# Sums of the expert outputs at the head of the next layer, behind the layer barrier, tile by tile with the x stage

## The edit

- The loop pass no longer ends with the sums. SP issues the y loads of the first four tiles, the next layer's parameter rows and its first `w_in` block, and then reports its end; DVE reports its end without sums. Behind the barrier the next pass begins with the sums: DVE adds tile i+2 and then evacuates tile i's transpose. After the last layer the sums and the stores run behind the last barrier. The y buffers move to SBUF places that the x stage doesn't use.
- DVE no longer scales x; ACT does (`scale_x`).
- PE starts the LRU products of the first 512 tokens after four tiles and puts one group of eight between the turns of the later tiles. Their order is now by token half first.
- x is awaited in quarters in place of halves, and the first layer's rows and `w_in` blocks are issued ahead of the loop.
- The last norms ahead of the output projection, of the last differential head and of MLA, go from POOL (a power of -0.5) to ACT (square root) and DVE (reciprocal), and `yl_lo` is computed later.
- The signal of the gate logits moves to another semaphore, whose later counts rise by one.

```diff
@@ SP @@
+            load_rows(0)
+            load_in(0, 0)
+            load_in(1, 0)
             with sp.Fori(0, DEPTH) as l:
                 new_layer(sp, l)
-                sp.dma_start(rows, ...).then_inc(s_row, 16)
-                load_in(0)
-                load_in(1)
+                with sp.If(l > 0):
+                    for i in range(NYG, T):
+                        sp.wait_ge(c_x, i - NYG + 1)
+                        load_y(i)
+                    load_in(1, l)
+                    sp.wait_ge(c_x, T)
...
                 sp.wait_ge(y_done, 1)
-                for i in range(T):
-                    if i >= NYG:
-                        sp.wait_ge(c_x, i - NYG + 1)
-                    for k in range(2):
-                        row = k * SEQ + i * P
-                        sp.dma_start(yg[i % NYG][k], yd[row:row + P, :]).then_inc(s_yg[i % NYG], 16)
-                with sp.If(l > DEPTH - 2):
-                    for i in range(T):
-                        sp.wait_ge(c_x, i + 1)
-                        sp.dma_start(xrd[tile(i), :], X[:, i, :]).then_inc(s_out, 16)
+                for i in range(NYG):
+                    load_y(i)
+                with sp.If(l < DEPTH - 1):
+                    load_rows(DEPTH - 1)
+                    load_in(0, DEPTH - 1)
                 sp.drain().then_inc(end_sp, 1)
             sp.wait_ge(s_layer, DEPTH + 1)
+            for i in range(T):
+                sp.wait_ge(c_x, i + 1)
+                if i + NYG < T:
+                    load_y(i + NYG)
+                sp.dma_start(xrd[tile(i), :], X[:, i, :]).then_inc(s_out, 16)
@@ POOL @@
-                for p in range(DH):
+                for p in range(DH - 1):
                     pool.wait_ge(dv_os, 2 * p + 1)
                     rstd(ors[:, p, :], oss[:, p, :], T, pl_o)
-                pool.wait_ge(dv_os, 2 * DH + 1)
-                rstd(mrs, mss, T, pl_o)
@@ ACT @@
+            def scale_x(i):
+                act.wait_ge(pl_rs, i + 1)
+                if i >= 2:
+                    act.wait_ge(pe_xn, 2 * (i - 1))
+                A(xs[i % 2], X[:, i, :], ACT.Copy, scale=rs1[:, i:i + 1]).then_inc(a_xs, 1)
...
                 for i in range(T):
-                    if i % 4 == 0:
-                        act.wait_ge(s_x[i // 4], 16 * 4)
+                    if i % 2 == 0:
+                        act.wait_ge(s_x[i // 2], 16 * 2)
+                    with act.If(l > 0):
+                        act.wait_ge(c_x, i + 1)
                     if i >= 2:
                         act.wait_ge(a_ss, i - 1)
                     A(xsq[i % 2], X[:, i, :], ACT.Square, scale=D ** -0.5,
                       accum_out=ms1[:, i:i + 1]).then_inc(a_ss, 1)
+                    if i >= 1:
+                        scale_x(i - 1)
+                scale_x(T - 1)
...
+                act.wait_ge(dv_os, 2 * DH + 1)
+                A(mrs, mss, ACT.Sqrt, bias=c_eps)
+                A(ors[:, DH - 1, :], oss[:, DH - 1, :], ACT.Sqrt, bias=c_eps).then_inc(a_o, 1)
                 A(yl_hi.bitcast(F32R), yl[:, :, :], ACT.Copy).then_inc(a_wh, 1)
@@ DVE @@
+            def combine_y(i, loads):
+                dve.wait_ge(s_yg[i % NYG], loads)
+                V.scalar_tensor_tensor(X[:, i, :], yg[i % NYG][0], gate1[:, i:i + 1], X[:, i, :], ALU.mult,
+                                       ALU.add).then_inc(c_t, 1)
+                dve.wait_ge(c_t, i + 1)
+                V.scalar_tensor_tensor(X[:, i, :], yg[i % NYG][1], gate2[:, i:i + 1], X[:, i, :], ALU.mult,
+                                       ALU.add).then_inc(c_x, 1)
...
+                with dve.If(l > 0):
+                    combine_y(0, 32)
+                    combine_y(1, 32)
                 for i in range(T):
-                    dve.wait_ge(pl_rs, i + 1)
-                    if i >= 2:
-                        dve.wait_ge(pe_xn, 2 * (i - 1))
-                    V.tensor_scalar(xs[i % 2], X[:, i, :], rs1[:, i:i + 1], None, ALU.mult).then_inc(dv_xs, 1)
-                    if i >= 1:
-                        xn_out(i - 1)
-                xn_out(T - 1)
+                    if i + 2 < T:
+                        with dve.If(l > 0):
+                            combine_y(i + 2, 32 * ((i + 2) // NYG + 1))
+                    if i == 0:
+                        dve.wait_ge(pe_par, 1)
+                        V.tensor_copy(prm, bank(7, 0, NROW)).then_inc(dv_par, 1)
+                        dve.wait_ge(dv_par, 1)
+                    xn_out(i)
...
                 V.tensor_reduce(mss, oss[:, DH:HEADS, :].rearrange("p h t -> p t h"), AX.X, ALU.add).then_inc(dv_os, 1)
-                scale_o(DH - 1)
-                dve.wait_ge(a_wh, KC + 1)
-                V.tensor_tensor(yl_lo.bitcast(F32R), yl[:, :, :], yl_hi, ALU.subtract).then_inc(dv_wl, 1)
+                dve.wait_ge(a_o, 2 * DH + 1)
+                V.reciprocal(mrs, mrs)
+                link(V.reciprocal(ors[:, DH - 1, :], ors[:, DH - 1, :]))
...
                 scale_y(0)
+                scale_o(DH - 1)
                 scale_y(1)
                 y_out(0)
                 y_low(0)
+                dve.wait_ge(a_wh, KC + 1)
+                V.tensor_tensor(yl_lo.bitcast(F32R), yl[:, :, :], yl_hi, ALU.subtract).then_inc(dv_wl, 1)
...
-                for i in range(T):        # the same sums as in combine_y, then a wait for all
-                    ...
-                dve.wait_ge(c_x, T)
                 dve.drain().then_inc(end_dve, 1)
+            dve.wait_ge(s_layer, DEPTH + 1)
+            for i in range(T):
+                combine_y(i, 64 * (DEPTH - 1) + 32 * (i // NYG + 1))
@@ PE @@
-                for i in range(T):
-                    pe.wait_ge(dv_xs, i + 1)
+                def turn_x(i):
+                    pe.wait_ge(a_xs, i + 1)
...
+                def lru_major(m):
+                    f, c = m % 4, m // 4
+                    b = take(("lru", m))
+                    for k in range(KC):
+                        ins = MM(bank(b), w_in_sb[0][:, k, f * P:f * P + P], xnT[:, k, 512 * c:512 * c + 512],
+                                 start=(k == 0), stop=(k == KC - 1))
+                    ins.then_inc(pe_pj, 1)
+                turn_x(0)
+                pe.wait_ge(s_row, 32 * l + 32)
+                TR(bank(7, 0, NROW), rows, ident[0:NROW, 0:NROW]).then_inc(pe_par, 1)
+                for i in range(1, T // 2):
+                    turn_x(i)
+                pe.wait_ge(s_win[0], 48 * l + 16)
+                for i in range(T // 2, T):
+                    turn_x(i)
+                    if i == T // 2:
+                        pe.wait_ge(dv_xe, T)
+                    lru_major(i - T // 2)
                 pe.wait_ge(dv_xe, 2 * T)
+                for m in range(4, 8):
+                    lru_major(m)
```

More of the change, by code:

```diff
@@ L304, in build @@
         xgT_ov = at(XT_AT, KC, P)
-        yg = [[at(8 * KB * k + 4 * KB * m, D) for m in range(2)] for k in range(NYG)]
+        YG_AT = [96, 108, 112, 124, 128, 136, 140, 144]
+        yg = [[at(YG_AT[2 * k + m] * KB, D) for m in range(2)] for k in range(NYG)]
         def new(*shape, parts=P):
@@ L399, in build @@
                                      "biases_in"))
-        s_x = [sem(f"x_half{k}_in", False) for k in range(2)]
+        s_row = sem("param_rows_in", False)
+        s_win = [sem(f"w_in{k}_in", False) for k in range(2)]
+        s_yg = [sem(f"y_rows{k}_in", False) for k in range(NYG)]
+        s_x = [sem(f"x_quarter{k}_in", False) for k in range(4)]
         g_ov, g_os = sem("ov_rows_gathered", False), sem("ov_y_scattered", False)
@@ L403, in build @@
         g_y = [sem(f"y_scattered{k}", False) for k in range(2)]
-        s_row, s_bc, s_wq, s_wr, s_wab, s_wout, s_xrs = (
-            sem(n) for n in ("param_rows_in", "param_bcast_in", "latent_w_in", "router_w_and_norm2_gain_in",
+        s_bc, s_wq, s_wr, s_wab, s_wout, s_xrs = (
+            sem(n) for n in ("param_bcast_in", "latent_w_in", "router_w_and_norm2_gain_in",
                              "lru_gate_w_in", "w_out_in", "x_rows_saved"))
-        s_win = [sem(f"w_in{k}_in") for k in range(2)]
         s_xr = [sem(f"x_tile{k}_in") for k in range(2)]
@@ L414, in build @@
             sem(n) for n in ("params_turned", "params_ready", "lambda_dots", "lambda_exp", "params_derived"))
-        a_ss, pl_rs, dv_xs, pe_xn, dv_xe = (
+        a_ss, pl_rs, a_xs, pe_xn, dv_xe = (
             sem(n) for n in ("x_squared", "x_rstd", "x_scaled", "x_turned", "x_evacuated"))
@@ L438, in build @@
                              "logits_out"))
-        dv_rt, pe_rt, dv_gs, a_r, dv_slot, dv_idx, pl_xg0 = (
-            sem(n) for n in ("route_vector", "route_tensor", "gate_logits", "route_exp", "overflow_slots",
+        dv_rt, pe_rt, a_r, dv_slot, dv_idx, pl_xg0 = (
+            sem(n) for n in ("route_vector", "route_tensor", "route_exp", "gate_logits_then_overflow_slots",
                              "gather_index", "xg_zeroed"))
@@ L448, in build @@
                              "hidden_out", "down", "y_evacuated"))
```

(91 more changed lines are left out.)

## The computation

```python
for l in range(DEPTH):                                   # DEPTH = 2
    hn = rms_norm(x, norm1_g[l])
    proj = hn @ w_in[l]                                  # first 512 columns: lru_x, lru_gate
    ...                                                  # three mixers: RG-LRU, differential attention, MLA
    # y_diff: rms_norm over each head's 64 columns; y_mla: rms_norm over all 384 columns
    x = x + jnp.concatenate([y_lru, y_diff, y_mla], axis=-1) @ w_out[l]
    x = x + hierarchical_moe(rms_norm(x, norm2_g[l]), ...)   # per token: gate1 * y1 + gate2 * y2, 32 experts
return x
```

## Where the time went without the edit

| | us |
|---|---|
| median of 3 runs | 2156.86 |
| lowest, highest | 2156.22, 2163.12 |
| profiled execution, its own time | 2166.34 |
| its span in the profile | 2164.5 |
| busy: PE / DVE / ACT / POOL | 1968.0 / 1284.7 / 1005.5 / 461.4 |
| mean granted TensorE clock, share of full speed | 0.946 |

### One profiled run, no edit

One profiled execution on the slowest core, in us unless ns is written; L12 is line 12 of the kernel. 1 busy time (PEld: TensorE's weight loads), 2 busy tenths in 40 slices (PEclk: granted clock), 3 DMA queues, 4 the chain that ended last, 5 costly groups with the idle time before them and its releaser, 6 DMA issues.

```text
span 2164.5 us, 27821 instructions
## 1 busy us (share of the span) xinstructions
PE 1968.0 (91%) x9286; PEld 1415.4 (65%) x9286; DVE 1284.7 (59%) x2521; ACT 1005.5 (46%) x1902; POOL 461.4 (21%) x390
## 2 busy tenths in 40 slices
PE   6999998999799799999479999899997988999992
PEld 3445656888688677677235456478886876767761
DVE  3144366888565666666442443678885657666663
ACT  2023147888411466666220232578883115666660
POOL 1143030000100134334012421400001002333330
PEclk9999989999799799999789999989998988999996
DMA  7020121122032999999640201211221349999978
GB/s 273 30 88 27 66 59 29 32 58 90 20 117 95 384 343 359 361 367 337 252 176 30 88 27 66 59 30 31 59 89 49 117 159 377 338 363 365 361 266 323
DMA packets 118275, 365.74 MB, mean 169 GB/s; under 512 B 19107, under 2 KB 27917, under 8 KB 118157
## 3 DMA queue, kind: packets, MB, share of 16 engines
q1 hardware_dynamic: 98572, 326.45, 42.3%
q0 software_dynamic: 18432, 33.60, 4.1%
q10 hardware_dynamic: 1152, 4.19, 0.5%
HBM read 322.23 MB, written 75.50 MB: 184 GB/s over the span
## 4 chain that ended last, share of the span: by engine, by line
PE 82%; DVE 7%; DMA 3%; issue 3%; POOL 2%; ACT 2%; SPq 0%; POOLq 0%; another core or an unknown queue 0%; ACTq 0%; DVEq 0%
PE PS L1994 16%; PE PS L1684 14%; PE PS L2015 10%; PE PS L1950 8%; PE PS L1844 7%; PE PS L1818 7%; PE PS L1711 5%; PE PS L1831 4%; PE PS L1979 3%; POOL mem L634 1%; DMA mem<-y_rows 1%; PE PS L1898 1%; DVE mem L1286 1%; PE PS L1776 1%; DMA mem<-h_rows,gidx 1%
## 5 line engine op out<-in xcount | busy, mean ns | idle before, releaser
L1547 DVE TENSOR_TENSOR w_up_low<-mem,w_up_high 128x2048 fp32r<-128x2048 f32 x128 | 287.6, 2288 | 196.3 <-ACT w_up_high L955 196.2
L1684 PE MATMUL PS<-mem 128*128 128x384 f32 (+1 forms) x1024 | 331.0, 479 | 0.0
L632 POOL TENSOR_SCALAR mem<-mem 128x1 f32<-128x1 f32 (+4 forms) x126 | 51.4, 408 | 1136.9 <-DVE mem L1321 450.7
L1684 PEld LDWEIGHTS PS<-mem 128*128 128x128 f32 x1024 | 191.5, 190 | 120.5 <-issue 3.1
L879 ACT ACTIVATE mem<-mem 128x1024 f32<-128x1024 f32 (+7 forms) x288 | 221.1, 770 | 81.5 <-DVE mem L1286 81.4
L1286 DVE CUSTOM_DVE_ANT_0 mem<-PS,mem 128x1024 f32<-128x1024 f32 (+7 forms) x288 | 210.5, 754 | 67.6 <-PE PS L1818 64.9
L955 ACT ACTIVATE w_up_high<-mem 128x2048 fp32r<-128x2048 f32 x128 | 237.4, 1906 | 23.5 <-DMA mem<-in_exp_w 23.5
L1844 PEld LDWEIGHTS PS<-mem 128*128 128x128 f32 x1728 | 220.5, 195 | 21.6 <-issue 10.6
L2015 PE MATMUL PS<-mem 128*128 128x512 f32 x512 | 231.9, 595 | 2.6 <-ACT mem L974 2.6
L1994 PE MATMUL PS<-w_up_high,rows_high 128*128 128x512 f32 x512 | 224.3, 438 | 0.0
L1844 PE MATMUL PS<-mem 128*128 128x64 f32 x1728 | 218.8, 273 | 0.0
(11 more groups left out here) (261 smaller groups left out, 3091.0 us busy)
## 6 DMA issues: line engine op xcount, KB each, us to landing
mem<-in_exp_w SPq DMA_DIRECT2D x192, 1024.0 KB, 12.1
mem<-y_rows SPq DMA_DIRECT2D x32, 512.0 KB, 7.2
mem<-in_w_in SPq DMA_DIRECT2D x6, 1536.0 KB, 8.3
k_stack<-qk_parts SPq DMA_DIRECT2D x36, 256.0 KB, 4.3
q_stack<-qk_parts SPq DMA_DIRECT2D x36, 256.0 KB, 6.5
out<-mem SPq DMA_DIRECT2D x2, 4096.0 KB, 20.3
mem<-in_w_out SPq DMA_DIRECT2D x16, 512.0 KB, 7.9
mem<-out SPq DMA_DIRECT2D x16, 512.0 KB, 4.2
```

The costliest lines, as they stand in the source:

```text
L1547: V.tensor_tensor(w_up_lo[b % 4][c].bitcast(F32R), w_up[b % 4][c], w_up_hi[b % 2][c], ALU.subtract).then_inc(m_wl, 1)
L1684: ins = MM(bank(b, 0, n), xnT[:, k, tile(i)], w_in_sb[g % 2][:, k, 0:n], start=(k == 0), stop=(k == KC - 1))
```

## Measured

Faster: a run takes 0.98% less time than it did.

The changed kernel takes 2136.4 us (median of four runs, 2136.09 to 2137.82) against 2156.54 us before: the ratio is 0.9902, with a 95% interval from 0.9881 to 0.9923. The profiled execution has a span of 2135.6 us. The profiled execution of before (2166.34 us) is one of the long ones. Where a stage ends with the LRU products, its end is read at the start of the next product behind them.

The account below looks back on a forecast made before the run. The prediction saw nothing computing at the layer boundary, where loads, sums, barrier and x stage precede the LRU products. Boundary -12, first layer -5.5, norms -4 and end +1 sum to -20.5 us, giving 2136.5 us; range 2126 to 2149.

Parts of the forecast that it names:

- The layer boundary, forecast -12 us: Between the layers: barrier ahead of the sums near 1067, LRU products from about 1093, ending near 1152 in place of 1164.
- DVE's pace behind it: At the layer boundary: two sums and two 0.64 us evacuations per tile, 3.9 us, in place of two passes.
- The turns between the products: At the layer boundary: four turns of x tiles between the LRU products, costing some 4 us.
- The first layer, forecast -5.5 us: First layer's x stage: x in quarters, earlier weights; LRU products start at 23 in place of 32.40, gaining 5.5 us.
- The last norms, forecast 2 us a layer: Last attention norms leave POOL (3.55 us); ACT's root needs a 1.28 us table load; 2 us per layer stay, -4.
- The end, forecast +1 us: End of the run: sums are also fed by loads; barrier and earlier stores cost about 1 us.
- The way to slower that was feared: SP's drain holds the barrier until loads land (some 10 us); first LRU products at lower clock; about 2164 us; slower 0.04.

## Looking back

### Why the total was right, and which of its terms were not

**The main cause.** The kernel went from 2156.54 to 2136.4 us mainly because PE starts the LRU products when four of eight tiles are through the x stage. With all turns (the transposes of x on PE) put back in front of the products, it took 2147.57 us: 4.2 us came back in the first layer and 7.1 us at the layer boundary, 11.3 of the 20.1 us gained.

**The layer boundary, forecast -12 us, measured -8.1: the term that was mis-sized.** The forecast put the barrier 6 us after the first y load, where SP has issued its loads, and the first LRU product 32 us after it. The first sum started 9.4 us after that load (before: 5.0) and the first product 36.8 us after it. The forecast looked only at SP's loads as what holds the barrier; the chain of waits of the changed kernel shows PE's sequencer in fifteen empty passes through the loop over possible overflow blocks of the experts (this data has none), 0.74 us each, till 8.2 us after the first y load. Before the change the 27 us of sums hid them. With these loops skipped on four engines, the first sum came at 7.9 us, and the issue of SP's loads with its end came last; with SP's end reported ahead of its loads alone, nothing moved (9.4 us). So of the 3.4 us by which the barrier came late, the loops account for 1.5 and SP's own issue, which takes longer than forecast, for 1.9. The 5.0 us that the y rows need were reached by neither variant. The other 1.3 us of the late start are what is left of several steps; the largest wait lies in the first tile, where DVE stood idle for 3.9 us until PE had turned tile 0 and the parameter rows. Ahead of that, ACT had waited 1.7 us for POOL's 1/rms, which POOL made beside DVE's sums. DVE's pace behind it, forecast at 3.9 us a tile, was 3.7 to 3.9. The turns between the products and the lower clock at their start cost 3.2 us, where 4 were forecast, so 3.9 us of the 12 are missing.

**What each part of the boundary is worth.** The sums behind the barrier, ACT's scaling and the earlier loads give little by themselves: with the LRU products late and all else changed, the boundary took 102.1 us, against 103.2 before and 95.1 with everything. With only the sums put back in front of the barrier it took 106.1 us, of which 6.5 us are a wait for y rows behind a weight load that this variant itself made, so about 4.5 us are left for the place of the sums. By that figure, which is worked out and not measured, the whole change without the moved sums would give 3.6 of the 8.1 us, so the early products and the moved sums need each other.

**The first layer, forecast -5.5 us, measured -8.2.** The first LRU product was forecast at 23 us and came at 21.9; the four turns between the products cost 2.5 us (57.56 us from the first product to the end of the stage, against 55.04), not 4. The forecast sum for this layer's end, 23 + 55.2 + 4, is 82.2 us; it was 79.5. With the products behind all turns they ended at 83.7 us, so the other 4.0 of the 8.2 us belong to the rest of the change in this stage (x in quarters, the earlier weight loads, ACT's scaling), which wasn't taken apart.

**The last norms, forecast 2 us a layer, measured 3.0.** From the last addition of the last head to the output projection it is 9.5 us in place of 12.4 or 12.5, in both layers; with the norms back on POOL, 12.5 again. The mis-sized term is POOL's side. The forecast counted its power alone (3.55 us), but from the end of DVE's last reduction to the first scaling it was 4.7 us: POOL came late from the last head's norm, and its addition ahead of the power took 0.70 us, where one earlier in the same stage took 0.20. In its place stand 1.2 us (the last 0.3 of the 1.28 us table load, most of which runs beside the reductions, two roots and two reciprocals) and 0.6 us for the last head's scaling, which now lies between the scalings of MLA's outputs. And POOL's 3.55 us was not the price of the operation alone. With the norms back on POOL, the same 128x8 power took 1.64 us by itself and 3.56 us when it started beside a DVE subtraction of two SBUF tensors, which the change moves away as well. A kernel that leaves the power on POOL and moves only the subtraction wasn't tried, so how much of the 3.0 us needs the move to ACT stays open. The Trainium skill, page "GPSIMD Engine Reference", section 1 "Specifications", says that GpSimd shares its SBUF interfaces with VectorE and contends with DVE instructions that have two SBUF inputs; these rows agree.

**The end, forecast +1 us, measured +1.3.** The size was right, and what makes it up is a trade that the forecast did not have: the sums end later and the stores earlier. The first sum comes 9.3 us after the first y load in place of 5.0, and the last one ends 31.7 us after it in place of 26.6 to 27.0. But the run ends 4.0 us behind the last sum in place of 7.8. The stores now go out between the y loads, the first of them 12.8 us after the first y load; before, all of them were issued behind the last y load, from 17.1 to 17.5 us on. With the sums back in front of the barrier, and the stores in their old place, the 7.8 us are back. With the empty loops skipped the end takes 34.4 us, as before the change.

**The total.** The forecast terms -12, -5.5, -4 and +1 add up to -20.5 us, which from the median of 2156.86 is 2136.4 (put as 2136.5), and 2136.4 was measured. The boundary fell short by 3.9 us, and the first layer (2.7) and the norms (2) made up for it. The hit to a tenth is the luck of errors with opposite signs. The measured stages add up to -21.0, the medians differ by 20.1; the rest lies within the spread of the executions.

**The way to slower that was feared** had two parts. That SP's end waits till its loads have landed is ruled out: a weight load of 2 MB was issued at 1048.39 and took 14.9 us to land, and the first sum behind the barrier started at 1052.30. The lower clock at the first LRU products is there, and small: a granted clock of 0.91 of 2.4 GHz in the first sixteen products at the boundary, which took 7.76 us, against 1.00 and 7.03 us in the next sixteen.

**What the traces alone would have misled to.** The first traces of the two kernels differ by 28.9 us, 8.8 more than the medians. The trace of before came from an execution of 2166.34 us. A second trace of the same kernel was shorter by 6.6 us (2157.9 against 2164.5), and the last addition of the first layer's attention came 5.9 us earlier in it. In the first trace the granted clock between 282 and 296 us was 0.55 of 2.4 GHz, near the lower level of 1.2 GHz; in the second 1.00, though PE's work had the same gaps ahead of it (up to 1.64 us). The Trainium skill, page "TensorE: Matmul & The Clock Gate", Part 1, says that the number of products at the lower clock varies between executions of one kernel; these two traces agree.

### What to carry to other kernels

When work moves behind a barrier, list everything that this work used to hide in front of it, empty loops and DMA issue included, since the barrier then ends with the slowest of them. Tile-by-tile order at a stage head pays through its consumer: the sums behind the barrier, the scaling on ACT and the earlier loads were together worth about 1 us at the boundary until the products that use the tiles were started at half of them. Before a difference of two traces is explained, set each trace's own time beside its kernel's median, and compare stages.

### What the runs showed of the hardware that was not expected

- A loop pass with a test that fails and no work costs PE's sequencer 0.74 us here; fifteen of them are 11 us (1039.9 to 1051.1 in the changed kernel).
- POOL's short operations stretch beside DVE operations that read two SBUF tensors. Timeline of the changed kernel, the two operations of one 1/rms while DVE waits, and then beside DVE's sums:

```profile
1062.68 0.19 POOL L652 TENSOR_SCALAR mem<-mem 128x1 f32<-128x1 f32 x1 [1.39 <-ACT mem L762]
1062.95 0.55 POOL L654 TENSOR_TENSOR mem<-mem 128x1 f32<-128x1 f32 x1
...
1069.30 1.09 POOL L652 TENSOR_SCALAR mem<-mem 128x1 f32<-128x1 f32 x1 [5.79 <-ACT mem L762]
...
1070.37 1.28 DVE L1080 SCALAR_TENSOR_TENSOR mem<-mem 128x1024 f32<-128x1024 f32 x1
1070.47 1.59 POOL L654 TENSOR_TENSOR mem<-mem 128x1 f32<-128x1 f32 x1
```

- POOL's own next pass begins late: in the changed kernel its first operation comes at 1057.70, 5.4 us behind the first sum that its signal released; before the change it came 2.8 us behind the first instruction that the signal released on ACT (1091.69 against 1088.93). With the sums back in front of the barrier it was 2.7 us again. What fills this time isn't shown.
